# MoE expert loop: transposed gather for four experts at a time, four strips of TensorE side by side, b_down added once, expert weights in 16 KB runs

## What was changed

The rows of four experts are gathered together, and the gather writes the transposed result at once (token rows are the stationary operand, the 0/1 matrix of 4 x 64 slots the moving one); each expert of a group does two of the eight 128-row tiles for the next group. The biases, the 32 sample rows of the gather and the spreading of slot numbers and weights over the partitions use row strips of 32 and column strips of 64 of the array. The scatter matrix is no longer built on VectorE and turned on TensorE, but made in one VectorE operation from rows that TensorE spreads. `b_down`, weighted by the routing weights, is added once by the scatter in front of the first expert. Weight rows are assigned to partitions so that each partition reads 16 KB in one run; before, it read two runs of 8 KB (gate and up) or four of 4 KB (down). The loop holds eight experts in its body. The first gather for four experts is done ahead of the loop.

```diff
         BGU = ar(5376, 2 * FF)
-        BD = ar(7424, D)
-        XG = ar(13736, 512)
-        XT = ar(8448, KT, SLOTS)
-        AT = ar(8960, 4, P)
-        YB = ar(9472, 512)
+        POST = ar(5376, NTOK)[96:128]
+        GWT = ar(5376 + NTOK, NTOK)[96:128]
+        YB = ar(7424, 512)
+        AT = ar(7936, 4, P)
+        XT = [ar(8448, KT, GROUP, SLOTS), ar(3072, KT, GROUP, SLOTS)]
+        SEL = ar(10496, 3, GROUP, SLOTS)
...
+        GU_BANKS, DOWN, TURN, SCATTER, XT_BANK, POS_BANK = (0, 1), 2, 3, (4, 5), 6, 7
+        GW_BANK = DOWN
+        FIRST_BANKS = (6, 7, 2, 3)
+        ROUTE_BANKS = (4, 5)
+        LAST_BANKS = ((4, 5), (2, 3), (6, 7))
...
+            def bias_rows(nb, half):
+                r = slice(32 * (1 + nb), 32 * (2 + nb))
+                c = half * 1024 + nb * 512
+                return mm(PS[64 * half:64 * half + 64, GU_BANKS[nb], :], EROW[r], BGU[r, c:c + 512],
+                          start=True, stop=False, tile_position=(32 * (1 + nb), 64 * half))
+            pe.wait_ge(sem("expert_biases_loaded"), 64)
...
+                pe.wait_ge(sem("sel_ready"), r * (NE // GROUP + 1) + 1)
+                pe.wait_ge(sem("scatter_added"), r * (3 * (NE + 1)) + 1)
+                for j in range(4):
                     for half in range(2):
-                        last = mm(PS[64 * half:64 * half + 64, 2, :], SEL[0:m, t, :],
-                                  XN[0:m, t, half * 512:(half + 1) * 512], start=t == 0, stop=t == 2,
-                                  tile_position=(0, 64 * half))
-                last.then_inc(sem("gathered"), 1)
-            def turn_gathered(n):
-                pe.wait_ge(sem("xg_kept"), n + 1)
-                for c in range(4):
-                    last = nc.tensor.transpose(PS[:, 2, c * P:(c + 1) * P], XG[:, c * P:(c + 1) * P], ident)
-                last.then_inc(sem("xg_turned"), 1)
...
+                            m = ROWS[t]
+                            last = mm(PS[:, FIRST_BANKS[j], half * 256:(half + 1) * 256],
+                                      XN[0:m, t, c * P:(c + 1) * P], SEL[0:m, t].rearrange("p e s -> p (e s)"),
+                                      start=t == 0, stop=t == 2)
+                    last.then_inc(sem("gathered"), 1)
...
-            def expert(it, q, pair, odd):
+            def expert(it, q, xt, group, pair, i, odd):
+                if i % GROUP == 0:
+                    pe.wait_ge(sem("xt_ready"), xt)
...
-                        last = mm(PS[64 * half:64 * half + 64, nb, :], XT[:, k, :], w[:, k % 2, c:c + 512],
+                        last = mm(PS[64 * half:64 * half + 64, GU_BANKS[nb], :], XT[i // GROUP][:, k, i % GROUP, :],
+                                  w[:, k % 2, c:c + 512],
                                   start=False, stop=k == KT - 1, tile_position=(0, 64 * half))
...
                     if k == 1:
                         pe.wait_ge(sem("y_rows_ready"), it + 1)
                         pe.wait_ge(sem("sw_ready"), it + 1)
-                        for half in range(2):
...
                         scatter(3 * q, 0)
-                    elif k == 3:
+                    elif k == 4:
                         scatter(3 * q + 1, 1)
-                    elif k == 5:
-                        scatter(3 * q + 2, 2)
                 last.then_inc(sem("gate_up_ready"), 1)
-                gather(q + 1)
+                c0 = 2 * (i % GROUP)
+                if i % GROUP == 0:
+                pe.wait_ge(sem("xt_ready"), xt + i % GROUP)
+                for half in range(2):
+                    c = c0 + half
+                    for t in range(2):
+                        mm(PS[:, XT_BANK, half * 256:(half + 1) * 256], XN[:, t, c * P:(c + 1) * P],
+                           SEL[:, t].rearrange("p e s -> p (e s)"),
+                           start=half == 0 and t == 0, stop=False, skip_group_check=True)
+                pe.wait_ge(sem("erow_ready"), it + 2)
+                pe.wait_ge(sem("expert_steps"), 2 * it + 1)
+                for half in range(2):
+                    bias_rows(0, half)
+                for half in range(2):
+                    bias_rows(1, half)
+                def sample_rows(tile, half):
+                    h = slice(64 * half, 64 * half + 64)
+                    c = (c0 + tile) * P + 64 * half
+                    mm(PS[h, XT_BANK, tile * 256:(tile + 1) * 256], XN[0:NTS, 2, c:c + 64],
+                       SEL[0:NTS, 2].rearrange("p e s -> p (e s)"), start=False, stop=True,
+                       tile_position=(0, 64 * half), skip_group_check=True)
+                def spread(src, bank, half):
+                    return mm(PS[64 * half:64 * half + 64, bank, 0:NTOK], EROW[96:128], src, start=True, stop=True,
+                              tile_position=(96, 64 * half))
+                for half in range(2):
+                    sample_rows(0, half)
+                for half in range(2):
+                    spread(POST, POS_BANK, half)
+                for half in range(2):
+                    sample_rows(1, half)
+                for half in range(2):
+                    last = spread(GWT, GW_BANK, half)
+                last.then_inc(sem("side_done"), 1)
+                pe.wait_ge(sem("act_ready"), it + 1)
                 for c in range(4):
-                    last = nc.tensor.transpose(PS[:, 4, c * P:(c + 1) * P], AC[:, c * P:(c + 1) * P], ident)
+                    last = nc.tensor.transpose(PS[:, TURN, c * P:(c + 1) * P], AC[:, c * P:(c + 1) * P], ident)
                 last.then_inc(sem("act_turned"), 1)
-                gate_up_biases(it + 1, 1)
+                scatter(3 * q + 2, 2)
+                pe.wait_ge(sem("gw_rows_kept"), it + 1)
                 pe.wait_ge(sem("at_ready"), it + 1)
...
-                        last = mm(PS[64 * half:64 * half + 64, 5, :], AT[:, k % 4, 64 * (k // 4):64 * (k // 4) + 64],
+                        last = mm(PS[64 * half:64 * half + 64, DOWN, :], AT[:, k % 4, 64 * (k // 4):64 * (k // 4) + 64],
                                   w[:, k % 4, half * 512:(half + 1) * 512],
-                                  start=False, stop=k == KT - 1, tile_position=(0, 64 * half))
...
-                        pe.wait_ge(sem("selw_ready"), it + 1)
-                        for t in range(3):
-                            n = ROWS[t]
-                            turned = nc.tensor.transpose(PS[:, 3, COL0[t]:COL0[t] + n],
-                                                         SELW[0:n, t].rearrange("p a s -> p (a s)"), ident[0:n, 0:n])
-                        turned.then_inc(sem("sw_turned"), 1)
-                        turn_gathered(q + 1)
...
-                turn_gathered(r * (NE + 1))
+                gather_first(r)
+                with pe.Fori(0, groups // 2) as h:
+                    for i in range(2 * GROUP):
+                        it = r * NE + h * (2 * GROUP) + i
...
-            def select(n, e):
-                if n is not None:
-                    dve.wait_ge(sem("gathered"), n)
-                v.tensor_tensor(SEL, bc(cst("iota64"), 1, 3), bc(POSM[:, bass.ds(e, 1), :].rearrange("p a t -> p (a t)"), 2, SLOTS),
+            def select(e):
+                v.tensor_tensor(SEL, bc(bc(cst("iota64"), 1, GROUP), 1, 3), bc(POSM[:, :, bass.ds(e, GROUP)], 3, SLOTS),
                                 ALU.is_equal).then_inc(sem("sel_ready"), 1)
             def expert_row(e):
-                v.tensor_scalar(EROW[0:NE, :], cst("ones")[0:NE, 0:SLOTS], cst("expert")[0:NE, bass.ds(e, 1)], None,
+                v.tensor_scalar(EROW, cst("ones")[:, 0:SLOTS], cst("turn")[:, bass.ds(e, 1)], None,
                                 ALU.mult).then_inc(sem("erow_ready"), 1)
...
+            for half in range(2):
+                v.tensor_copy(SW[64 * half:64 * half + NE, 0:NTOK], PS[0:NE, ROUTE_BANKS[0], 0:NTOK])
+            v.tensor_copy(GWT, PS[0:NE, ROUTE_BANKS[0], 0:NTOK])
+            dve.wait_ge(sem("routes_turned"), 2)
+            v.tensor_copy(POST, PS[0:NE, ROUTE_BANKS[1], 0:NTOK]).then_inc(sem("sw_ready"), 1)
+            dve.wait_ge(sem("sw_ready"), 1)
...
+            def expert(it, q, group, e, i):
+                dve.wait_ge(sem("side_done"), it + 1)
+                if i == 0:
+                    dve.wait_ge(sem("gathered"), group)
+                    select(e + GROUP)
+                expert_row(e + 1)
+                for t in range(2):
+                    dve.wait_ge(sem("scattered"), 3 * q + t + 1)
+                    add_scattered(t, SCATTER[0])
+                dve.wait_ge(sem("gate_up_ready"), it + 1)
+                gu = PS[:, 0:2, :].rearrange("p b (c two) -> p b c two", two=2)
+                v.tensor_scalar(G1, gu[:, :, :, 0], 7.0, None, ALU.min).then_inc(sem("gate_ready"), 1)
...
+                dve.wait_ge(sem("expert_steps"), 2 * it + 2)
+                v.scalar_tensor_tensor(AC.rearrange("q (t p) -> q t p", t=4),
```

(187 more changed lines are left out.)

59 lines of the change are left out of this document (15 added, 44 removed).

## What the kernel has to compute

```python
def moe_ffn(h, w_router, b_router, w_gate_up, b_gate_up, w_down, b_down):
    ...
    logits = tok @ w_router + b_router
    top_val, top_idx = lax.top_k(logits, TOP_K)
    top_w = jax.nn.softmax(top_val, axis=-1)
    ...
    def expert_block(args):
        xe, e = args
        gu = xe @ w_gate_up[e] + b_gate_up[e]
        g = jnp.minimum(gu[:, 0::2], SWIGLU_LIMIT)
        u = jnp.clip(gu[:, 1::2], -SWIGLU_LIMIT, SWIGLU_LIMIT)
        act = (u + 1.0) * (g * jax.nn.sigmoid(SWIGLU_ALPHA * g))
        return act @ w_down[e] + b_down[e]

    yb = lax.map(expert_block, (xb, block_e))
    out = jnp.zeros((n_tok, d), jnp.float32).at[row_tok].add(yb.reshape(n_rows, d) * row_w[:, None])
```

## Baseline

| | before |
|---|---|
| time, median of 3 runs | 1504.71 us |
| time of the profiled execution, as far as given: its span, first to last instruction | 1499.6 us |
| PE busy | 1416.6 us (94%) |
| PE weight loads | 542.2 us (36%) |
| DVE busy | 414.1 us (28%) |
| ACT busy | 279.0 us (19%) |
| moved by DMA | 470.19 MB, mean 314 GB/s |
| chain that ended last | PE 90%, DVE 5%, ACT 4%, issue 1%, DMA 0% |

### One profiled run, no edit

The page is one execution under the profiler, slowest core; times in us unless marked ns, Lnnn a source line. Parts: engine busy times, 40 slices in busy tenths (PEclk is TensorE's granted clock), DMA queues, the critical chain, the costliest instruction groups (busy, mean ns, idle before and its releaser), DMA issues.

```text
span 1499.6 us, 16322 instructions
## 1 busy us (share of the span) xinstructions
PE 1416.6 (94%) x6562; PEld 542.2 (36%) x6562; DVE 414.1 (28%) x663; ACT 279.0 (19%) x519; POOL 34.2 (2%) x42
## 2 busy tenths in 40 slices
PE   7997788997788999999999999999999999999998
PEld 3476444344442333333333333333333333333332
DVE  1347720134042222223222222222222222222223
ACT  2135233113321111111111111111111111111110
POOL 0012400000000000000000000000000000000000
PEclk9998778998987999999999999999999999999999
DMA  9151078742183999999999999999999999999992
GB/s 346 72 194 39 1 259 338 255 174 90 56 336 143 368 382 394 377 394 397 399 389 385 400 399 401 391 387 397 397 401 400 381 395 390 382 395 384 382 390 85
DMA packets 95533, 470.19 MB, mean 314 GB/s; under 512 B 6401, under 2 KB 6657, under 8 KB 60660
## 3 DMA queue, kind: packets, MB, share of 16 engines
q1 hardware_dynamic: 93812, 463.69, 78.8%
q0 software_dynamic: 1696, 6.14, 1.3%
HBM read 463.94 MB, written 5.88 MB: 313 GB/s over the span
## 4 chain that ended last, share of the span: by engine, by line
PE 90%; DVE 5%; ACT 4%; issue 1%; DMA 0%; SPq 0%; DVEq 0%; ACTq 0%
PE PS L907 30%; PE PS L943 16%; PE PS L887 7%; PE PS L869 6%; PE PS L837 4%; PE PS L363 4%; PE PS L663 3%; PE PS L390 2%; PE PS L917 2%; PE PS L705 2%; PE PS L878 1%; PE PS L623 1%; PE PS L932 1%; PE PS L952 1%; PE PS L717 1%; ACT arena L1681 1%
## 5 line engine op out<-in xcount | busy, mean ns | idle before, releaser
L907 PE MATMUL PS<-ring,arena 128*64 128x512 f32 x1792 | 410.7, 600 | 0.8 <-ACT arena L1779 0.8
L1463 DVE TENSOR_TENSOR X<-X,PS 128x1024 f32<-128x1024 f32 (+1 forms) x99 | 120.3, 1217 | 695.9 <-PE PS L887 695.9
L943 PE MATMUL PS<-ring,arena 128*64 128x512 f32 x1024 | 241.6, 615 | 0.0
L907 PEld LDWEIGHTS PS<-ring,arena 128*64 128x64 f32 x1792 | 120.6, 137 | 276.1 <-issue 276.1
L1791 ACT ACTIVATE arena<-arena 128x512 f32<-128x512 f32 x32 | 20.1, 629 | 553.9 <-DVE arena L1484 553.9
L943 PEld LDWEIGHTS PS<-ring,arena 128*64 128x64 f32 x1024 | 69.7, 140 | 147.4 <-issue 120.9
L887 PE MATMUL PS<-arena 64*128 64x512 f32 x396 | 111.2, 640 | 0.9 <-ACT arena L1799 0.9
L869 PE MATMUL PS<-arena 128*64 128x512 f32 (+1 forms) x396 | 98.1, 613 | 2.9 <-issue 2.9
L837 PE MATMUL PS<-arena 32*64 32x512 f32 x264 | 71.3, 618 | 0.0
L887 PEld LDWEIGHTS PS<-arena 64*128 64x128 f32 x396 | 30.0, 184 | 80.6 <-issue 80.6
L907 PE MATMUL PS<-arena 128*64 128x512 f32 x256 | 57.6, 592 | 0.0
(11 more groups left out here) (323 smaller groups left out, 1083.4 us busy)
## 6 DMA issues: line engine op xcount, KB each, us to landing
ring<-in_w_gate_up SPq DMA_DIRECT2D x112, 2048.0 KB, 11.8
ring<-in_w_down SPq DMA_DIRECT2D x64, 2048.0 KB, 10.0
arena<-in_w_gate_up SPq DMA_DIRECT2D x16, 2048.0 KB, 15.0
ring<-in_w_in SPq DMA_DIRECT2D x6, 2048.0 KB, 17.2
ring<-in_cache_win_k SPq DMA_DIRECT2D x8, 1024.0 KB, 7.1
ring<-in_cache_win_v SPq DMA_DIRECT2D x8, 1024.0 KB, 10.8
ring<-in_w_out SPq DMA_DIRECT2D x2, 2048.0 KB, 13.8
ring<-in_cache_mem_k SPq DMA_DIRECT2D x4, 1024.0 KB, 7.7
```

The lines of the kernel that those rows point to most:

```text
L907: last = mm(PS[64 * half:64 * half + 64, nb, :], XT[:, k, :], w[:, k % 2, c:c + 512], start=False, stop=k == KT - 1, tile_position=(0, 64 ...
L943: last = mm(PS[64 * half:64 * half + 64, 5, :], AT[:, k % 4, 64 * (k // 4):64 * (k // 4) + 64], w[:, k % 4, half * 512:(half + 1) * 512], ...
L1463: v.tensor_tensor(x, x, PS[0:n, b:b + 2, :], ALU.add).then_inc(sem("scatter_added"), 1)
```

## Measured

Faster: a run takes 5.1% less time than it did.

The changed kernel takes 1429.99 us (median, 1429.3 to 1432.84) against 1504.75 us measured beside it: ratio 0.9494, 95% interval 0.9471 to 0.9518, or 74.8 us less. The forecast was 1450 us with 1418 to 1486.

What follows compares the result with a forecast made beforehand. The prediction took TensorE and the weight stream as joint limits, with the stream's likeliest period 29.8 us: 1504.7 - 64 (loop) + 9 (setup) = 1450 us, range 1418 to 1486 us, chance of faster 0.89.

Steps and rivals of the forecast that it cites:

- Both TensorE and the stream have to become faster: In the expert loop: TensorE never idle, DMA engines 99% busy at 395 GB/s, so the change pays only if both speed up.
- The slow part of the stream is about as long as the down units with their short runs: In each period: two thirds near 425 GB/s, the rest near 340, about as long as two down units; partly waiting for slots.
- TensorE's saving of 1.4 to 3.3 us per expert: In the loop: 7.2 us of TensorE work leave, 3.9 to 5.8 us come back, for a period of 28.5 to 30.4 us.
- the added terms: TensorE per expert: transposed gather about 1.8 us, sample rows and spreading 1.0 or 1.9 us, biases 1.1 or 2.1 us.
- VectorE's and ScalarE's chain stays hidden: In the loop: the VectorE and ScalarE chain stays hidden behind the side work; no size given.
- The stream's floor of 29.6 us at 425 GB/s: Weight loads per expert: 12.58 MB at 425 GB/s throughout need 29.6 us; likeliest period 29.8 us.
- Setup of 9 us: Ahead of the loop, not overlapped: first four-expert gather some 7 us more than the old, turning the routes about 2 us.
- 64 us saved: Whole loop: 32 experts at 2.0 us saved each, with 29.8 us as the likeliest period.
- The strongest way to a slower kernel: Weight stream stays at 395 GB/s, 31.8 us per expert, only 9 us setup remain: about 1514 us; chance of slower 0.07.

## Afterwards

### Why the prediction was right, and where its terms were off

**The main cause.** TensorE's shorter work per expert made the kernel faster, and the longer weight runs added to it once TensorE no longer held the stream back. With TensorE's part of the change and the old short runs the kernel took 1453.11 us, 53.8 us less than the kernel before (1506.93 us). With the long runs alone it took 1511.05 us, 0.3% more. With both it took 1429.99 us, 23.1 us less than with TensorE's part alone. So some 54 of the 75 us are TensorE's part by itself, and the remaining 21 to 23 us are the runs, which are worth nothing without it. TensorE's part was not taken apart by runs; with it go the loop body of eight experts instead of two and VectorE's lighter work on the scatter matrix.

**"Both TensorE and the stream have to become faster": half right.** Before, the DMA engines looked 99% busy at a mean of 395 GB/s, but they were not a limit: TensorE had no idle time and never waited for a load, while the queue of loads waited for TensorE to free slots. With the long runs and TensorE as before, the period stayed at 32.23 us (32.12 before). A busy DMA share does not tell a full queue from a slowed one, and neither does the queue's wait for slots, which is nearly as long after the change (784 us of the 900 from 500 to 1400 us) as before it (867 us of 980). What tells them apart is whether TensorE waits for loads (never before, 63 us after) and how long a 2 MB gate and up unit takes from issue to landing: a median of 11.8 us before, 24.2 us after, when more loads lay queued behind one another.

**"The slow part of the stream is about as long as the down units with their short runs": wrong as a cause.** The forecast left open how much of the slow part was waiting for slots; it was nearly all. With the same short runs and the changed kernel's work on TensorE the rate lay at 403 to 431 GB/s in slices of 2.7 us, without a dip, and with long runs and the old work on TensorE dips to 151 GB/s remained. Short runs cost 2.4% of the rate, 417 against 427 GB/s.

**TensorE's saving of 1.4 to 3.3 us per expert: too small.** The forecast's period for TensorE was 28.5 to 30.4 us. With half of the weight bytes left out, so that TensorE waits for no load, it was 28.22 us at a granted clock of 1.00. An expert of the kernel before took 31.84 us at that clock, so 3.6 us were saved (3.9 us against the mean of 32.12). The forecast took out 7.2 us: b_down 1.07, gather 2.89, two bias pairs 2.14 and the turnings 1.13. These are lengths of records, which overlap at their ends; from start to start the same pieces take 1.00, 2.73, 0.95 and 1.00, and 1.13, together 6.8 us. Of the added terms the gather was well sized (1.8 us forecast, 1.93 us measured); the side block of biases, sample rows and spreading was taken as 2.1 to 4.0 us and measured 1.46 us, a wait included. So 3.4 us came back where the forecast had 3.9 to 5.8, and 6.8 less 3.4 gives 3.4 of the 3.6 us saved. At the rate of two strips, where a pair of 512-column records starts every 0.43 us, its 8 records each of 512, 256 and 288 columns would need 1.72 + 0.86 + 0.97 = 3.55 us by estimate, so more than two strips did run together. The Trainium skill ("TensorEngine Tiling (Array Packing)", Key Properties) says that different tiles work in parallel; the trace agrees, with biases, sample rows and spreading, which lie in different row strips, starting within 0.04 us of each other.

**"VectorE's and ScalarE's chain stays hidden": nearly.** TensorE waits 0.23 us per expert for VectorE's last operation of the activation, which takes 1.10 us in the order that the long runs need. With the short runs put back it takes 0.69 us, and TensorE's products wait for nothing there.

**The stream's floor of 29.6 us at 425 GB/s: right.** The changed kernel's mean period is 29.22 us at 427 to 428 GB/s, and 12.58 MB / 0.4275 is 29.4 us. The mean lies below that because the first seven experts, which start with a full ring, take 28.20 us, TensorE's own pace; the other 24 take 29.50 us on average. That it is the stream which lengthens the period is shown from both sides: with half of the bytes the period falls to 28.22 us; with short runs it rises to 29.95 us, and taking 12 of 32 gate and up products from TensorE there moves it only to 29.89 us. The forecast took 29.8 us for the period and 31.84 us, from one expert, for that of before, whose mean was 32.12 us: five of its 31 periods took 33.5 us, with the granted clock at 0.50 for a part of each, the others 31.84. Both together are 0.9 us per expert, some 28 us, on the pessimistic side.

**Setup of 9 us: half of what it was.** The loop's first turning came 17.6 us later. The forecast priced the first gather at TensorE's rate in the loop, 7 us more than the old one, and gave 2 us to turning the routes. The timeline ahead of the loop, before and then after, with the first gather and the first gate and up products behind it:

```profile
452.54 5.58 PE L869 MATMUL PS<-arena 128*64 128x512 f32 x12 [2.94 <-issue]
...
460.75 1.97 PE L907 MATMUL PS<-ring,arena 128*64 128x512 f32 x4 [0.83 <-ACT arena L1779]
```

```profile
455.49 25.29 PE L888 MATMUL PS<-arena 128*128 128x256 f32 x48 [0.20 <-issue]
...
481.62 5.01 PE L918 MATMUL PS<-ring,arena 128*64 128x512 f32 x16 [0.84 <-ACT arena L1845]
```

From the gather's start to the first product are 8.21 us before and 26.13 us after: 17.9 us more, in which the full ring loads nothing. The gather also starts 3.0 us later, of which turning the routes is 0.6 us by the timelines and the rest lies ahead of the routing, where two of the runs with the same code up to there differ by 1.8 us; and the first expert is 3.3 us shorter up to its turning. The windows of the kernel after around it (the number ahead of the DMA share is the granted clock) show why the gather took so long:

```profile
430.00:440.00 10.00, 5.16 (x58) 3.22 (x56) 9.28 (x19) 2.89 (x6) 0.00 (x0) 1.00 1.02 435
440.00:445.00 5.00, 3.46 (x22) 1.70 (x22) 1.56 (x11) 1.68 (x2) 0.00 (x0) 0.50 0.99 423
445.00:448.00 3.00, 0.00 (x0) 0.00 (x0) 2.55 (x16) 0.21 (x1) 0.00 (x0) 0.50 0.31 131
...
460.00:470.00 10.00, 10.00 (x20) 5.02 (x18) 0.00 (x0) 1.17 (x2) 0.00 (x0) 0.50 0.00 0
...
485.00:490.00 5.00, 5.00 (x24) 1.50 (x22) 1.22 (x1) 0.00 (x0) 0.00 (x0) 1.00 0.00 0
```

TensorE was busy 5.16 of the 10 us up to 440 us, the granted clock was 0.50 (1.2 of 2.4 GHz) from there, and it stayed there through the routing and the whole gather: 48 records in 25.29 us are 0.53 us each, while the same instruction in the loop at 1.00 takes 0.24 us (8 in 1.93 us). It is not the change that lowered the clock: the old gather, too, ran at 0.50 and took 5.58 us, against 2.89 us in the loop. This is the window of the kernel before around it:

```profile
452.50:458.00 5.50, 5.46 (x12) 1.08 (x12) 0.00 (x0) 0.94 (x1) 0.00 (x0) 0.50 0.00 0
```

The change put more work into this stretch. The forecast's setup was some 9 us too cheap and its loop some 26 us too dear (64 us saved against 89.8 us over the periods measured), which leaves the forecast about 17 us too high. That the two errors go against each other, so that the forecast missed by 20 us only, is luck. The other 3 us of its miss are the difference between the spans of the two profiled executions (71.4 us) and the medians (74.8 us). That a gather at the full clock would give back about half of these 25 us is an estimate from these two rates and was not tried.

**The strongest way to a slower kernel** was that the stream stays at 395 GB/s whatever the runs are, which gave 1514 us. It did not come: even with the short runs the stream ran at 417 GB/s as soon as the slots came free in time.

### What to carry to other kernels

Where a load stream and TensorE look equally busy, ask whether TensorE ever waits for a load before giving either a price: shortening TensorE's work, which never waited, gave 54 us, and a faster stream gave nothing by itself and 23 us afterwards. Small products of few rows are worth placing in different row strips: here they took 1.46 us where two strips would have needed some 3.55 us by estimate. Price work that is moved ahead of a loop at the clock of that place: the gather that took 0.24 us per record in the loop took 0.53 us behind the routing, in which TensorE was partly idle.

### What the runs showed of the hardware that was not expected

- One core's weight stream from HBM holds 427 to 428 GB/s for 0.86 ms with 16 KB runs, and 417 GB/s with 4 and 8 KB runs; four times longer runs for the down weights and twice longer ones for the rest are worth 2.4%. The Trainium skill ("DMA: Bandwidth & Descriptors", Specifications) gives about 358 GB/s as the HBM limit of a core, which is half of what it gives for the stack that two cores share, and a fabric ceiling of 435 GB/s. For this program on one core the measurement decides, and it lies above the first and just under the second.
- The granted clock stayed at 0.50 through 25 us of a gather in which TensorE was busy 10.00 of 10 us by the records, and was 1.00 in the window of 485 to 490 us, behind the first gate and up products at 481.62 us. Before the change it was the same: 0.50 through the first gather, and 0.97 in the window of 465 to 470 us, behind the first gate and up products at 460.75 us. Why the gather did not raise it was not tried.
- The granted clock also fell within the loop, with TensorE busy 200.00 of 200 us by the records: in the kernel before with the long runs alone it was 0.97 in the window of 700 to 900 us, where three experts took 33.48 to 33.54 us instead of 31.84. In the profiled execution of the kernel before this happened to five of 31 experts. What set it off was not tried.
